# A mixture-of-experts loop: running each block through one more pipeline step, with paired semaphores for the weight loads

## The chip, the cores and the metric

The kernel runs on one core of a Trainium2 chip. The metric is the device time of one execution in microseconds (us), the median over several runs. The engines are TensorE (PE; its weight loads PEld), VectorE (DVE), ScalarE (ACT), GpSimd (POOL) and SyncE (SP). Sixteen DMA engines are shared by all queues of the core.

## The reference, cut to what matters

One layer of an encoder: a token mixing stage, then a mixture of experts for 1088 tokens of width 1024, then a layer norm. The change lies in the routed experts alone. Each token goes to 6 of 64 experts of width 256; the rows of an expert are cut into blocks of 128.

```python
def expert_block(args):
    tok, e = args
    xb = h_pad[tok]                                   # gather 128 token rows
    hid = jax.nn.silu(xb @ w_gate[e]) * (xb @ w_up[e])
    return hid @ w_down[e]

yb = lax.map(expert_block, (row_tok.reshape(n_blocks, MOE_BLOCK), block_e))
yb = yb.reshape(rows, d) * row_w[:, None]
return jax.ops.segment_sum(yb, row_tok, num_segments=t + 1)[:t]   # scatter-add
```

## The kernel before

The kernel has stages one after the other, each a block of instructions for every engine; a stage begins on all engines when the one before has ended on all. The stages of interest are `routing_stage`, which makes the tables of blocks and starts the first weight loads, and `expert_stage`, which runs the loop over the blocks. Here it runs 77 blocks (numbered from 0) for 64 experts, so most experts have one block and some have two. `final_stage`, the last layer norm, follows.

**One block.** POOL gathers up to 128 token rows from `tok` into `xg` (`gather`, L1754 index copy, L1757 DMA). PE transposes them into `p_tr` (`turn_x`, L1818). All products are made to full precision by splitting both operands into a high part (ACT copies it with rounding) and a low part (DVE subtracts): `x_h`/`x_l`, `up_h`/`up_l`, `dn_h`/`dn_l`, `hid_h`/`hid_l`, with three matmuls for each product. PE multiplies x with gate and up weights side by side into `p_gu` (`up`, 24 matmuls, L1799). ACT takes silu into `sg` (L1701), DVE multiplies with the up half and the routing weight into `hid` (`hidden`, L1848), PE transposes it (`turn_hid`, L1826), and PE multiplies it with the down weights into `p_dn` (`down`, 12 matmuls, L1811). ACT copies the product to `y` (`y_out`, L1706). POOL adds the 128 rows to `acc` in HBM with an indirect accumulating DMA (`scatter`, L1763 index copy, L1768 DMA).

**The order in the loop.** Every engine has its own hand-written order for the step of block n:

- PE: `up(n)`, `turn_x(n+1)`, `down(n-1)`, `turn_hid(n)`
- ACT: `silu(n)`, `x_high(n+1)`, half of the up weights' split for n+2, `hid_high(n)`, `y_out(n-1)`, `down_high(n)`, the other half of the split for n+2
- DVE: `hidden(n)`, `x_low(n+1)`, `up_low(n+2)` first half, `hid_low(n)`, `down_low(n)`, `up_low(n+2)` second half
- POOL: `gather(n+3)`, `scatter(n-1)`

Block 0 has a prologue: ACT and DVE split the up weights of blocks 0 and 1 there. ACT does those of block 0 before it comes to the gathered rows of block 0.

**Buffers.** `y`, `xg`, `x_h`, `up_h`, `dn_h` and their low parts have two places each. `y_out(n)` waits until scatter n-2 has landed, since it takes the same place in `y`. A scatter waits until the scatter before has landed, since both add to `acc`.

**Weights.** SP loads gate, up and down weights of each expert (1024 KB each) into 3 places for gate and up and 2 for down. A load waits for its place to be free (`up_l_done` or `dn_l_done`, L1651 and L1660), and for the load of the same kind of the expert before to have landed (L1654 and L1662), because each kind has one semaphore. The first 3 and 2 loads are issued in `routing_stage` (L1514, L1519), with the same waits.

Of the kernel before, what the change touches and what calls it, by code (L numbers as in the profile page):

```python
# [13 lines left out]
P = 128  # L14
# [25 lines left out]
DN_SLOTS = 2  # L40
SLOT_SETS = N_TILES + 1
# [1448 lines left out]
def routing_stage(nc, io, keep, rt):  # L1490

    with ExitStack() as ctx:
# [6 lines left out]
        whole, third, odd = (m.sb(n, [P, 1]) for n in ("whole", "third", "odd"))  # L1499
# [9 lines left out]
        def _(sp):  # L1509
            for e in range(UP_SLOTS):  # L1510
                for side, src, sem in ((0, io.w_gate, rt.gate_in), (1, io.w_up, rt.up_in)):
                    if e:
                        sp.wait_ge(sem, 16 * e)
                    sp.dma_start(rt.raw_up[:, e, side, :, :],  # L1514
                                 src[0, e].rearrange("(p k) n -> p k n", p=P)).then_inc(sem, 16)
                if e < DN_SLOTS:
                    if e:
                        sp.wait_ge(rt.down_in, 16 * e)
                    sp.dma_start(rt.raw_dn[:, e, :, :], io.w_down[0, e].rearrange("(p k) n -> p k n", p=P)).then_inc(  # L1519
                        rt.down_in, 16)  # L1520
# [17 lines left out]
        def _(pe):  # L1538
            pe.wait_ge(s_eo, 1)
            pe.transpose(pt[0:1, 0:P], eo[:, 0:1], keep.ident[:, :])  # L1540
            pe.transpose(pt[0:1, P:2 * P], third[:, 0:1], keep.ident[:, :])
            pe.transpose(pt[0:1, 2 * P:3 * P], odd[:, 0:1], keep.ident[:, :]).then_inc(s_t, 1)
# [5 lines left out]
        def _(v):  # L1548
# [21 lines left out]
            for slot, n, sem in ((third, UP_SLOTS, s_v), (odd, DN_SLOTS, s_eo)):  # L1570
# [3 lines left out]
                link(stt(out=slot[:, :], in0=whole[:, :], scalar=-float(n), in1=eo[:, :], op0=ALU.mult, op1=ALU.add), sem)  # L1574
            link(v.tensor_copy(rt.tab[0:1, 3, 0:NE], ends[0:1, :]))
            link(tt(evens[:, :], evens[:, :], ends[0:1, NE - 1:NE].to_broadcast([1, 64]), ALU.is_lt))
            link(v.reduce_sum(trip[:, :], evens[:, :], axis=mybir.AxisListType.X))
            link(ts(trip[:, :], trip[:, :], 2.0, None, ALU.mult))
            link(v.tensor_copy(rt.tab[0:1, 4, 0:1], trip[:, :]))
            v.wait_ge(s_t, 1)  # L1580
            link(v.tensor_copy(rt.tab[0:1, 0:3, 0:P], pt[0:1, 0:3 * P].rearrange("p (k n) -> p k n", k=3)))
# [6 lines left out]
def expert_stage(nc, io, keep, rt):  # L1588

    with ExitStack() as ctx:  # L1590
# [22 lines left out]
        gate_in, up_in, down_in = rt.gate_in, rt.up_in, rt.down_in  # L1613
# [5 lines left out]
        HEAD = 3  # L1619

        def wait(eng, sem, value):

            if not isinstance(value, int) or value > 0:
                eng.wait_ge(sem, value)

# [4 lines left out]
        def over_blocks(eng, body):  # L1630

            last = eng.value_load(rt.tab[0:1, 4, 0:1], min_val=N_EXP, max_val=P - 8)
            for n in range(HEAD):
                body(n, n % 2)
            with eng.Fori(2, last, 2) as b:
# [437 lines left out]
```

## Time and profile before

| | us |
|---|---|
| median of 3 runs | 1663.17 |
| lowest and highest | 1659.51, 1664.15 |
| the profiled execution | 1656.49 |
| its span, from the first to the last instruction | 1654.8 |

Over the span, PE is busy for 81%, DVE 67%, ACT 50%, POOL 46%. Such shares are means over stages with different limits. The change touches the stretch from 738 us to 1597 us of the span, and the step of one block is what has to be read. A wait in a view is the idle time of an engine before an instruction, with the one whose semaphore came last; such a wait costs time only when the engine that waits is the one that sets the pace.

### The profile page before, as it was taken

The numbers are of one execution on the slowest core, as the hardware profiler recorded it, in microseconds if no ns is written. First come the engines' busy times: TensorE is split into PE (matmuls) and PEld (weight loads), VectorE is DVE, ScalarE is ACT, GpSimd is POOL, SyncE is SP. The second block draws the span as 40 slices with busy tenths as digits, with TensorE's granted clock in tenths as the row PEclk, the third lists the DMA queues.
The fourth block names the chain that finished last, engine by engine and source line by source line (L and its number), as shares of the span: only waits on it lengthen the run. The fifth ranks groups of instructions, "written<-read, shape, count | busy, mean of one in ns | idle before, by whom it ended". The sixth has DMA issues, their size and how long they took to land. (4 is left out here: it accounts for less than half of the span.)

```text
span 1654.8 us, 22502 instructions
## 1 busy us (share of the span) xinstructions
PE 1337.8 (81%) x6080; PEld 1045.3 (63%) x6080; DVE 1105.0 (67%) x1480; ACT 834.8 (50%) x911; POOL 762.6 (46%) x811
## 2 busy tenths in 40 slices
PE   1397989879669999834999999999999988989920
PEld 1254656556357888723877787777777777778720
DVE  5930455262356777634888888788788777778858
ACT  2411101010543333204887887778777777778742
POOL 2477504410421433432566654566566334346634
PEclk9998989899879999866999999999999999999965
DMA  8223265272441221117888799989979999988643
GB/s 233 89 55 79 34 59 41 64 79 10 129 138 52 77 77 52 58 66 295 277 322 287 225 361 342 323 293 297 361 227 342 345 338 347 350 289 299 181 143 123
DMA packets 110606, 320.96 MB, mean 194 GB/s; under 512 B 30512, under 2 KB 61232, under 8 KB 85984
## 3 DMA queue, kind: packets, MB, share of 16 engines
q1 hardware_dynamic: 76256, 254.35, 46.3%
q0 software_dynamic: 27488, 63.16, 15.2%
q10 hardware_dynamic: 6816, 2.88, 0.9%
q8 instruction: 22, 0.36, 0.1%
q14 instruction: 24, 0.20, 0.1%
HBM read 282.87 MB, written 64.19 MB: 210 GB/s over the span
## 5 line engine op out<-in xcount | busy, mean ns | idle before, releaser
L1855 DVE TENSOR_TENSOR moe_up_l<-rt_raw_up,moe_up_h 128x2048 fp32r<-128x2048 f32 x158 | 361.3, 2288 | 44.3 <-ACT moe_up_h L1685 42.8
L1685 ACT ACTIVATE moe_up_h<-rt_raw_up 128x2048 fp32r x158 | 301.8, 1911 | 80.5 <-issue 62.7
L1768 POOL DMA_INDIRECT acc<-moe_y,moe_idx_s x77 | 152.2, 1976 | 282.6 <-DMA acc<-moe_y,moe_idx_s 258.7
L1799 PE MATMUL moe_p_gu<-moe_up_h,moe_x_h 128*128 128x512 f32 x616 | 252.1, 409 | 28.4 <-DVE moe_x_l L1864 28.4
L1876 DVE TENSOR_TENSOR moe_dn_l<-rt_raw_dn,moe_dn_h 128x2048 fp32r<-128x2048 f32 x77 | 176.7, 2295 | 105.4 <-ACT moe_dn_h L1726 105.4
L1799 PE MATMUL moe_p_gu<-moe_up_h,moe_x_l 128*128 128x512 f32 x616 | 244.3, 397 | 0.0
L1799 PE MATMUL moe_p_gu<-moe_up_l,moe_x_h 128*128 128x512 f32 x616 | 244.1, 396 | 0.0
L680 PE MATMUL mix_proj<-co_hT,co_win 128*128 128x384 f32 (+1 forms) x768 | 238.3, 472 | 6.5 <-PEq L102 6.5
L680 PEld LDWEIGHTS mix_proj<-co_hT,co_win 128*128 128x128 f32 x768 | 146.6, 192 | 94.6 <-issue 9.2
L1757 POOL DMA_INDIRECT moe_xg<-tok,moe_idx_g x80 | 139.0, 1737 | 63.6 <-POOL moe_idx_g L1754 63.6
L1726 ACT ACTIVATE moe_dn_h<-rt_raw_dn 128x2048 fp32r x77 | 148.3, 1926 | 22.4 <-DMA rt_raw_dn<-in_w_down_dram 11.9
L1799 PEld LDWEIGHTS moe_p_gu<-moe_up_h,moe_x_h 128*128 128x128 f32 x616 | 116.3, 189 | 63.8 <-DVE moe_x_l L1864 39.1
L1811 PE MATMUL moe_p_dn<-moe_dn_h,moe_hid_h 128*128 128x512 f32 x308 | 128.9, 419 | 28.2 <-DVE moe_dn_l L1876 28.2
L1799 PEld LDWEIGHTS moe_p_gu<-moe_up_h,moe_x_l 128*128 128x128 f32 x616 | 116.2, 189 | 28.2
L1799 PEld LDWEIGHTS moe_p_gu<-moe_up_l,moe_x_h 128*128 128x128 f32 x616 | 116.4, 189 | 24.8
L1811 PE MATMUL moe_p_dn<-moe_dn_h,moe_hid_l 128*128 128x512 f32 x308 | 121.8, 396 | 0.0
L1811 PE MATMUL moe_p_dn<-moe_dn_l,moe_hid_h 128*128 128x512 f32 x308 | 120.7, 392 | 0.0
L1754 POOL COPY moe_idx_g<-rt_idx 128x1 int32 (+1 forms) x80 | 105.5, 1319 | 19.8 <-PE moe_p_tr L1818 18.8
L1706 ACT ACTIVATE moe_y<-moe_p_dn 128x1024 f32<-128x1024 f32 x77 | 79.0, 1026 | 52.2 <-DMA acc<-moe_y,moe_idx_s 46.7
L1864 DVE TENSOR_TENSOR moe_x_l<-moe_p_tr,moe_x_h 128x512 fp32r<-128x512 f32 x156 | 100.0, 683 | 4.4 <-ACT moe_x_h L1712 4.2
L1763 POOL COPY moe_idx_s<-rt_idx 128x1 int32 (+1 forms) x77 | 94.1, 1222 | 17.7 <-ACT moe_y L1706 17.4
L1712 ACT ACTIVATE moe_x_h<-moe_p_tr 128x512 fp32r<-128x512 f32 x156 | 84.7, 596 | 32.5 <-PE moe_p_tr L1818 31.2
(399 smaller groups left out, 2314.6 us busy)
## 6 DMA issues: line engine op xcount, KB each, us to landing
rt_raw_up<-in_w_gate_dram SPq DMA_DIRECT2D x64, 1024.0 KB
rt_raw_up<-in_w_up_dram SPq DMA_DIRECT2D x64, 1024.0 KB
rt_raw_dn<-in_w_down_dram SPq DMA_DIRECT2D x64, 1024.0 KB
co_win<-in_w_in_dram SPq DMA_DIRECT2D x16, 512.0 KB
resid<-trunk_x SPq DMA_DIRECT2D x9, 512.0 KB, 2.6
proj_res<-resid SPq DMA_DIRECT2D x9, 512.0 KB
tok<-proj_x POOLq DMA_DIRECT2D x9, 512.0 KB
acc<-proj_x POOLq DMA_DIRECT2D x9, 512.0 KB
```

The source lines that it names most:

```text
L680: mm = pe.matmul(proj[:, pn % 3, 0:ln], win[:, i % RING, k, :], hT[:, k, lo:lo + ln], start=(k == 0), stop=(k == KD - 1))
L1685: act.activation(up_h[:, par, half, :, :], raw_up[:, bass.ds(slot, 1), half, :, :].rearrange("p a k n -> p (a k) n"), ACT.Copy).then_inc(u ...
L1726: act.activation(dn_h[:, par, :, :], raw_dn[:, bass.ds(slot, 1), :, :].rearrange("p a k n -> p (a k) n"), ACT.Copy).then_inc(dn_h_done, 1)
L1754: pool.tensor_copy(idx_g[:, par:par + 1], rt.idx[:, at(n)]).then_inc(index_g, 1)
L1757: pool.indirect_dma_start(out=xg[:, par, :], out_offset=None, in_=io.tok, in_offset=bass.IndirectOffsetOnAxis(ap=idx_g[:, par:par + 1], ax ...
L1763: pool.tensor_copy(idx_s[:, par:par + 1], rt.idx[:, at(n)]).then_inc(index_s, 1)
L1768: pool.indirect_dma_start(out=io.acc, in_=y[:, par, :], in_offset=None, out_offset=bass.IndirectOffsetOnAxis(ap=idx_s[:, par:par + 1], axi ...
L1799: mm = pe.matmul(p_gu[:, par, :].rearrange("p (a n) -> p a n", a=2), x, w, start=(i == 0), stop=(i == len(terms) - 1))
L1811: mm = pe.matmul(p_dn[:, h, :], a, w, start=(i == 0), stop=(i == len(terms) - 1))
L1855: low = tt(up_l[:, par, half, :, :], raw_up[:, bass.ds(slot, 1), half, :, :].rearrange("p a k n -> p (a k) n"), up_h[:, par, half, :, :].b ...
L1864: low = tt(x_l[:, par, 4 * h:4 * h + 4, :], p_tr[:, h, :].rearrange("p (k t) -> p k t", k=4), x_h[:, par, 4 * h:4 * h + 4, :].bitcast(F32) ...
L1876: tt(dn_l[:, par, :, :], raw_dn[:, bass.ds(slot, 1), :, :].rearrange("p a k n -> p (a k) n"), dn_h[:, par, :, :].bitcast(F32), ALU.subtrac ...
```

## The change

Each engine's order is stretched by one block on both sides. x is gathered, transposed and split two blocks ahead of its product, and the tail of a block (transposing `hid`, the down product, the scatter) comes one block later:

- PE: `up(n)`, `turn_hid(n-1)`, `turn_x(n+2)`, `down(n-2)`
- ACT: `silu(n)`, `hid_high(n-1)`, `x_high(n+2)`, half of the split for n+2, `down_high(n-1)`, `y_out(n-2)`, the other half for n+2
- DVE: `hidden(n)`, `hid_low(n-1)`, `x_low(n+2)`, `up_low(n+2)` first half, `down_low(n-1)`, `up_low(n+2)` second half
- POOL: `gather(n+4)`, `scatter(n-2)`

The last two steps are written out and leave out the work on blocks that do not exist. The weights' semaphores become one pair for gate and up together and one pair for down, by the parity of the expert, so a load waits for the landing of the expert two before. The first loads lose most of their waits. ACT waits for both semaphores of a pair, and reads two counts from the table, which gets one more row; `routing_stage` gets three small DVE instructions and one transpose more for them. The numbers of places in all buffers, the one `acc` and the waits of the scatters stay.

```diff
         def _(sp):
+            sp.sem_inc(rt.up_in[1], 32)
+            sp.sem_inc(rt.down_in[1], 16)
             for e in range(UP_SLOTS):
-                for side, src, sem in ((0, io.w_gate, rt.gate_in), (1, io.w_up, rt.up_in)):
-                    if e:
-                        sp.wait_ge(sem, 16 * e)
+                if e >= 2:
+                    sp.wait_ge(rt.up_in[e % 2], 32 * (e // 2) + 32 * (e % 2))
+                for side, src in enumerate((io.w_gate, io.w_up)):
...
-            def gate_up(e, slot, until):
+            def gate_up(e, slot, odd, until):
                 wait(sp, up_l_done, until)
                 sp.sem_inc(sp_go, 1)
-                for half, src, sem in ((0, w_g, gate_in), (1, w_u, up_in)):
-                    wait(sp, sem, e * 16)
-                    sp.sem_inc(sp_go, 1)
+                wait(sp, up_in[odd], e * 16 + 16 * odd)
+                sp.sem_inc(sp_go, 1)
+                for half, src in enumerate((w_g, w_u)):
...
+        def arrivals(eng, n):
+
+            top = 8 * N_EXP + 16
+            return [eng.value_load(rt.tab[0:1, k, at(n)], min_val=16, max_val=top) for k in (IN0, IN1)]
...
             def up_high_first(n, par):
-                e, slot = entry(act, 0, n, N_EXP - 1), entry(act, 1, n, UP_SLOTS - 1)
+                in0, in1 = arrivals(act, n)
+                slot = entry(act, THIRD, n, UP_SLOTS - 1)
                 wait(act, up_done, n - 1)
-                wait(act, gate_in, e * 16 + 16)
-                wait(act, up_in, e * 16 + 16)
+                wait(act, up_in[0], in0 * 2)
+                act.sem_inc(act_go, 1)
+                wait(act, up_in[1], in1 * 2)
...
-            def body(n, par):
-                first = isinstance(n, int) and n == 0
-                if first:
+            def body(n, par, more):
+                if isinstance(n, int) and n == 0:
                     for k in range(2):
+                        x_high(k, k)
                         up_high(k, k, up_high_first(k, k), 1)
-                        if k == 0:
-                            x_high(0, 0)
                 silu(n, par)
-                x_high(n + 1, 1 - par)
-                slot = up_high_first(n + 2, par)
-                hid_high(n, par)
-                if not first:
-                    y_out(n - 1, 1 - par)
-                down_high(n, par)
-                up_high(n + 2, par, slot, 1)
+                if known(n, 1):
+                    hid_high(n - 1, 1 - par)
+                if more:
+                    x_high(n + 2, par)
+                    slot = up_high_first(n + 2, par)
+                if known(n, 1):
+                    down_high(n - 1, 1 - par)
+                if known(n, 2):
+                    y_out(n - 2, par)
+                if more:
+                    up_high(n + 2, par, slot, 1)
...
-                gather(n + 3, 1 - par)
-                if not first:
-                    scatter(n - 1, 1 - par)
+                if more:
+                    gather(n + 4, par)
+                if known(n, 2):
+                    scatter(n - 2, par)
...
-                if first:
+            def body(n, par, more):
+                if isinstance(n, int) and n == 0:
                     turn_x(0, 0)
+                    turn_x(1, 1)
                 up(n, par)
-                turn_x(n + 1, 1 - par)
-                if not first:
-                    down(n - 1, 1 - par)
-                turn_hid(n, par)
-            last = over_blocks(pe, body)
-            down(last + 0, 0)
+                if known(n, 1):
+                    turn_hid(n - 1, 1 - par)
+                if more:
+                    turn_x(n + 2, par)
+                if known(n, 2):
+                    down(n - 2, par)
+            second, last = over_blocks(pe, body)
+            turn_hid(last, 0)
+            down(second, 1)
+            down(last, 0)
```

## Rows read from the trace of the kernel before

**Rows 1.** Windows: busy us of each engine (instructions), PEclk, DMA share, GB/s.

```profile
776.00:870.00 94.00, 88.74 (x424) 72.40 (x422) 79.67 (x66) 76.64 (x76) 51.43 (x35) 1.00 0.81 286
...
1290.00:1480.00 190.00, 169.78 (x779) 135.71 (x778) 146.59 (x120) 140.63 (x136) 75.88 (x69) 1.00 0.97 342
1480.00:1576.00 96.00, 91.56 (x438) 75.01 (x437) 81.41 (x65) 78.46 (x76) 64.12 (x41) 1.00 0.72 220
```

**Rows 2.** Waits, 745 to 1600 us: who waited for whom, us, times, longest.

```profile
PE moe_p_gu L1799 <- DVE moe_x_l L1864: 28.4, 55, 2.0
...
PE moe_p_dn L1811 <- DVE moe_dn_l L1876: 28.2, 35, 6.1
...
POOL moe_idx_s L1763 <- ACT moe_y L1706: 17.4, 11, 4.4
```

**Rows 3.** Timeline of PE: the first up product of two successive blocks.

```profile
1001.17 0.50 PE L1799 MATMUL moe_p_gu<-moe_up_h,moe_x_h 128*128 128x512 f32 x1 [0.28 <-DVE moe_x_l L1864]
...
1010.73 0.50 PE L1799 MATMUL moe_p_gu<-moe_up_h,moe_x_h 128*128 128x512 f32 x1
```

**Rows 4.** Source line of the scatter: durations, first and last start; waits of it.

```profile
L1768 POOL DMA_INDIRECT acc<-moe_y,moe_idx_s x77: 1579/1607/3655, 792.2 to 1592.0; - x77
...
  DMA acc<-moe_y,moe_idx_s: 258.7, 63
...
  ACT moe_y L1706: 46.7, 33
```

**Rows 5.** Timeline of ACT and POOL, in the stretch at DMA share 0.97.

```profile
1332.75 1.03 ACT L1706 ACTIVATE moe_y<-moe_p_dn 128x1024 f32<-128x1024 f32 x1 [1.41 <-DMA acc<-moe_y,moe_idx_s]
1333.53 1.61 POOL L1768 DMA_INDIRECT acc<-moe_y,moe_idx_s  x1 [5.92 <-DMA acc<-moe_y,moe_idx_s]
1343.81 1.03 ACT L1706 ACTIVATE moe_y<-moe_p_dn 128x1024 f32<-128x1024 f32 x1 [1.48 <-DMA acc<-moe_y,moe_idx_s]
1344.61 1.60 POOL L1768 DMA_INDIRECT acc<-moe_y,moe_idx_s  x1 [5.99 <-DMA acc<-moe_y,moe_idx_s]
```

**Rows 6.** Timeline of POOL, at the start of the stretch at DMA share 0.72.

```profile
1479.95 1.60 POOL L1768 DMA_INDIRECT acc<-moe_y,moe_idx_s  x1 [6.33 <-DMA acc<-moe_y,moe_idx_s]
...
1486.88 1.80 POOL L1768 DMA_INDIRECT acc<-moe_y,moe_idx_s  x1 [1.84 <-DMA acc<-moe_y,moe_idx_s]
```

**Rows 7.** Timeline of POOL, second scatter and two late ones: the index copies' waits.

```profile
800.60 1.23 POOL L1763 COPY moe_idx_s<-rt_idx 128x1 int32<-128x1 int32 x1 [2.14 <-ACT moe_y L1706]
...
1571.16 1.13 POOL L1763 COPY moe_idx_s<-rt_idx 128x1 int32 x1 [2.52 <-ACT moe_y L1706]
...
1580.91 1.13 POOL L1763 COPY moe_idx_s<-rt_idx 128x1 int32 x1 [1.56 <-ACT moe_y L1706]
```

**Rows 8.** Timeline of all engines, from the end of routing to the first y.

```profile
752.00 0.29 DVE L1585 COPY rt_wgt<-route_pw 128x128 f32<-128x128 f32 x1
...
754.76 0.33 SPq L1514 DMA_DIRECT2D rt_raw_up<-in_w_up_dram  x1
756.01 1.80 POOL L1782 MEMSET moe_xg<- 128x2048 f32 x1 [11.36 <-POOLq L102]
758.08 3.71 ACT L1685 ACTIVATE moe_up_h<-rt_raw_up 128x2048 fp32r x2 [46.84 <-issue]
...
764.05 1.97 PE L1818 MATMUL moe_p_tr<-keep_ident,moe_xg 128*128 128x128 f32 x8 [12.26 <-DMA moe_xg<-tok,moe_idx_g]
...
789.08 1.02 ACT L1706 ACTIVATE moe_y<-moe_p_dn 128x1024 f32<-128x1024 f32 x1
...
799.52 1.02 ACT L1706 ACTIVATE moe_y<-moe_p_dn 128x1024 f32<-128x1024 f32 x1
```

**Rows 9.** Page, group of the down weights' split: xcount, busy, mean ns, idle before.

```profile
L1726 ACT ACTIVATE moe_dn_h<-rt_raw_dn 128x2048 fp32r x77 | 148.3, 1926 | 22.4 <-DMA rt_raw_dn<-in_w_down_dram 11.9
```

**Rows 10.** Waits of SP's queue, 755 to 1600 us.

```profile
SPq L1651 <- DVE moe_up_l L1855: 254.5, 58, 16.6
...
SPq L1654 <- DMA rt_raw_up<-in_w_up_dram: 77.6, 35, 3.8
```

More of the change, by code:

```diff
@@ L1624, in wait, with known @@
                 eng.wait_ge(sem, value)
+        def known(n, first):
+            return not isinstance(n, int) or n >= first
         def dma_count(n, par):
@@ L1630, in over_blocks @@
         def over_blocks(eng, body):
-            last = eng.value_load(rt.tab[0:1, 4, 0:1], min_val=N_EXP, max_val=P - 8)
+            early = eng.value_load(rt.tab[0:1, TRIP, 0:1], min_val=N_EXP - BEFORE, max_val=P - 8 - BEFORE)
             for n in range(HEAD):
-                body(n, n % 2)
-            with eng.Fori(2, last, 2) as b:
+                body(n, n % 2, True)
+            with eng.Fori(HEAD - 1, early + (BEFORE - 2), 2) as b:
                 for u in (1, 2):
-                    body(b + u, u % 2)
-            return last
+                    body(b + u, u % 2, True)
+            body(early + (BEFORE - 1), 1, False)
+            body(early + BEFORE, 0, False)
+            return early + (BEFORE - 1), early + BEFORE
         def at(n):
@@ L1771, in scatter @@
                                         compute_op=ALU.add).then_inc(added[par], 16)
-            def body(n, par):
-                first = isinstance(n, int) and n == 0
-                if first:
-                    gather(0, 0)
-                    gather(1, 1)
-                    gather(2, 0)
-                gather(n + 3, 1 - par)
-                if not first:
-                    scatter(n - 1, 1 - par)
+            def body(n, par, more):
+                if isinstance(n, int) and n == 0:
+                    for k in range(4):
+                        gather(k, k % 2)
+                if more:
+                    gather(n + 4, par)
+                if known(n, 2):
+                    scatter(n - 2, par)
             pool.memset(xg[:, :, :], 0.0).then_inc(zeroed, 1)
             pool.wait_ge(zeroed, 1)
-            last = over_blocks(pool, body)
-            scatter(last + 0, 0)
+            second, last = over_blocks(pool, body)
+            scatter(second, 1)
+            scatter(last, 0)
+            wait(pool, added[1], dma_count(second, 1))
             wait(pool, added[0], dma_count(last, 0))
+            wait(pool, gathered[1], dma_count(second + 2, 1))
             wait(pool, gathered[0], dma_count(last + 2, 0))
-            wait(pool, gathered[1], dma_count(last + 3, 1))
         @block.tensor
```

113 lines of the change are left out of this document (64 added, 49 removed).

## The prediction

> **What bounds the kernel now.** I read the windows first, to see which stretch the change touches and which engines are full in it. The expert loop takes some 800 us, and in it PE is busy for 94% (88.74 of 94 us), 89% and 95% of three stretches, always at a granted clock of 1.00, which is the upper of its two levels [rows 1]. On this view PE is the bound, and the list of waits offers the change its food: PE waits 28.4 us for `x_l` and 28.2 us for `dn_l` [rows 2], together 7% of the loop. Both are latencies of a chain PE, ACT, DVE, PE inside one block, and one more block of distance removes them.
>
> How short is a block then? Two successive first up products stand 9.56 us apart where PE waits next to nothing [rows 3]. That is PE's floor.
>
> Then I looked at who stands at the end of the loop. The scatters start from 792.2 to 1592.0 us, 77 of them, so 76 steps of 799.8 / 76 = 10.52 us, and before 63 of the 77 POOL sat idle until the scatter before had landed [rows 4]. The reader should see that this is not a harmless idle time of a side engine. It is a chain: a scatter starts, lands, and lets the next one start. In the stretch at DMA share 0.97 it can be followed: `y` is written at 1332.75 on the landing of one scatter, which also lets the next start at 1333.53; that one lands at 1343.81, where the following `y` starts, and the next scatter starts at 1344.61 [rows 5]. So a scatter takes 1343.81 - 1333.53 = 10.28 us to land and 0.80 us pass to the next: 11.08 us per block, 1.5 us above PE's floor. There the chain holds back ACT (1.41 and 1.48 us before `y`), and through it everything else. Where the DMA engines are less busy, two scatters can stand 6.93 us apart [rows 6]. Over the loop ACT was held 33 times, 46.7 us [rows 4].
>
> The opposite wait, POOL's for a `y` that is not there yet, is 17.4 us in 11 cases [rows 2]. That is the most that the chain of scatters loses to late compute: 2% of it. A chain that is busy for 98% sets the pace, whatever the busy share of PE. PE's waits for x and down weights are largely time that it would otherwise have spent waiting for the chain.
>
> **The change part by part.** I cost it on the chain: first scatter, 76 steps, end.
>
> *The scatter and its buffers.* POOL's order (gather, scatter), the one `acc`, the wait of a scatter for the landing before it, the two places of `y`: all stay. No step of the chain gets a shorter instruction: 0. Bounds for a step, by the nearest rows: 6.93 us [rows 6] and 11.08 us [rows 5].
>
> *PE, ACT and DVE reordered.* This takes up to 28.4 + 28.2 us of PE's waits away [rows 2]. It gives the chain only what it loses to late `y`, at most 17.4 us. A wait for `y` counts only where the scatter before has landed already, which is so at the second scatter and in the tail: 2.14, 2.52 and 1.56 us [rows 7]. I take -6 us; bounds 0 and -17.
>
> *The first scatter.* Here the change costs. In the old order the first `y` was made in the step of block 1, at 789.08; the second, one step later, at 799.52 [rows 8]. The new order makes the first `y` in the step of block 2, hence at 799.52, and behind `down_high` in place of before it: that instruction takes 1.93 us, with 22.4 / 77 = 0.29 us of idle time before it in the mean [rows 9], +2.2. So it comes at 801.7, and the scatter 3.15 us after (792.2 - 789.08) as before: 805, against 792.2. That is +13 us. The start of block 2 itself I take as unmoved, with a bound of 3 us to each side, since two things there cancel. The stage opens earlier: it opened 0.92 us after SP's last issue in routing had run (754.76 + 0.33 to 756.01), and without those waits it opens as long after DVE's last copy (752.29), at 753.2: -2.8 us [rows 8]. And the start of block 0 is less covered: ACT split the first up weights at 758.08, in 3.71 us, under cover of the first gather, until 764.05; now it comes to them after the x of block 0, so they stand bare. That is +3.7 us for block 0, and the next two blocks take some of it back, as x for them is ready early.
>
> *Weight loads.* Gate and up of an expert go out together, and up to two experts can be in flight. But SP waits 254.5 us for `up_l` to free a place and 77.6 us for the landing of an up load [rows 10]; the places are as many as before, so most loads go out when they did. ACT is not short of weights, so nothing is gained there: 0. What does move is the compute: it runs about one block further ahead of the scatters, so one block's weights less compete with them by the end. One scatter of 6.93 in place of 11.08 us: -4 us; bounds 0 and -8.
>
> *Added instructions.* The three DVE instructions and the transpose in routing lie under the wait for the lists (DVE's last two copies wait for them): 0. The second count and wait on ACT, twice a block, I bound by once more the 0.29 us of idle time before a split [rows 9], 0.6 us a block; in the chain's stretches 1.41 us of waiting cover them [rows 5]. Without this cover they would stand on an ACT that is busy for 82% (76.64 of 94 us) [rows 1], and queued behind them are the splits that DVE and then PE wait for; that would matter only if the first rival below holds. The tail loses two useless splits of up weights; the last scatter is set by the one before it: 0.
>
> Sum: +13 - 6 - 4 = +3 us on the profiled execution's 1656.5, so 1659.5; it lies 6.7 us below the median of 1663.17, and a change of +3 there gives 1666. With the low bounds 10 - 17 - 8 = -15, with the high ones 16 - 0 - 0 = +16.
>
> The Trainium skill ("DMA: Bandwidth & Descriptors", section on the anatomy of one DMA on the GpSimd path) gives a DMA from GpSimd about 2.0 us and its bytes at 436 GB/s. By that an estimate for the 128 rows of 4 KB is 3.2 us, the chain would step in 4 us and bind nothing, and the sum would be that of the first rival below. This trace has 10.28 us for the landing [rows 5], so I go by the measured one.
>
> **The rivals.** *PE sets the pace (faster).* If a scatter's landing is no fixed cost but stretches because compute is late (its gather stands before it in the same queue), a faster PE shortens it. All 76 steps at 9.56: 76 x (10.52 - 9.56) = -73, with the first scatter's +13: -60 us, 1603. Against it: the 63 waits for a landing, and a DMA share of 0.97 in 190 us [rows 1, 4]. For it: the share is only 0.81 and 0.72 in other stretches, and steps of 6.93 exist. Half-way cases are the likelier ones: -10 to -30. It decides from three scatters at 6.93 in place of 11.08, -12 us, which brings the sum to -9. Chance 0.22.
>
> *More weights in flight slow the scatters (slower).* Both loads of an expert go out at once and meet the scatter more often. Each further scatter at 11.08 in place of 6.93 costs 4.15 us; five of 76 make +21, with the sum 1687. It decides from one, as the sum is then +7. The skill's page named above, section on queues and rings, says that a DMA engine takes turns between the queues that have work; then a longer weight queue alone would not slow a scatter, which keeps this chance small. Chance 0.16.
>
> *The loads do not get deeper at all.* The places rule, as SP's waits say; the rest of the change goes its way and the time is within 2 us of the kernel before, 1664. Chance 0.10.
>
> **How the numbers follow.** A measurement of this kernel can tell about 0.3%, 5 us. The forecast, the chain as it was with a first scatter that is later and waits that are given back, has 0.52: of this 0.08 falls below -5 us, 0.30 within, 0.14 above. Faster: 0.08 + 0.22 = 0.30. Same: 0.30 + 0.10 = 0.40. Slower: 0.14 + 0.16 = 0.30. The forecast's own range is 1648 to 1679. For 8 in 10 over all cases I go from 1646, which leaves out the larger part of the first rival, to 1682, which leaves out the end of the second.
>
> **What would show it.** Right: the first scatter at about 805, POOL's waits for `y` nearly gone, its waits for a landing in more than 63 cases, ACT held by scatters far longer than 46.7 us, PE's waits for `x_l` and `dn_l` gone but others in their place, the step at 1300 to 1470 us still 11.1. The chain would end at about 1595. Wrong: steps of the scatters clearly below 10.5 in the mean (first rival), or above (second); a first scatter below 800 would show that I mis-sized the start.

## The result, and the profile after

The changed kernel takes 1673.99 us (median of 11 runs, 1666.11 to 1677.94), the kernel before 1658.09 us (11 runs, 1652.97 to 1664.15): a ratio of 1.0085, with a 95% interval of 1.0064 to 1.0105. It is slower, by some 16 us; the forecast was 3 us slower. The profiled execution took 1667.75 us, its span is 1666.0 us.

The scatters of the changed kernel first (source line of the scatter; these answer to [rows 4]):

```profile
L1795 POOL DMA_INDIRECT acc<-moe_y,moe_idx_s x77: 1564/1607/3358, 802.3 to 1603.4; - x77
...
  DMA acc<-moe_y,moe_idx_s: 230.6, 66
```

The mean step is (1603.4 - 802.3) / 76 = 10.54 us, against 10.52 before. So the loop runs at the pace that it had, and nearly the whole loss is that it starts later. The absolute 802.3 hides part of it: in this execution the earlier stages were 7.0 us shorter, as the first gate load of `routing_stage` was issued at 731.40 and not at 738.41. (In the executions profiled below this load lies anywhere from 731.40 to 740.59, so I count from it.) From that load to the first scatter it is 70.9 us, against 53.8 before: +17.1.

Two lines of the kernel before that this rests on, its first gate load and its first up product:

```profile
738.41 0.33 SPq L1514 DMA_DIRECT2D rt_raw_up<-in_w_gate_dram  x1
...
768.03 0.80 PE L1799 MATMUL moe_p_gu<-moe_up_h,moe_x_h 128*128 128x512 f32 x1 [2.01 <-DVE moe_x_l L1864]
```

The start in the timeline of all engines of the changed kernel (it answers to [rows 8]):

```profile
731.40 0.33 SPq L1517 DMA_DIRECT2D rt_raw_up<-in_w_gate_dram  x1
...
746.54 1.80 POOL L1808 MEMSET moe_xg<- 128x2048 f32 x1 [8.92 <-POOLq L103]
...
756.17 1.97 PE L1846 MATMUL moe_p_tr<-keep_ident,moe_xg 128*128 128x128 f32 x8 [11.16 <-DMA moe_xg<-tok,moe_idx_g]
758.17 1.08 ACT L1731 ACTIVATE moe_x_h<-moe_p_tr 128x512 fp32r<-128x512 f32 x2 [53.59 <-PE moe_p_tr L1846]
760.22 3.71 ACT L1702 ACTIVATE moe_up_h<-rt_raw_up 128x2048 fp32r x2 [0.95 <-issue]
...
762.28 4.50 DVE L1887 TENSOR_TENSOR moe_up_l<-rt_raw_up,moe_up_h 128x2048 fp32r<-128x2048 f32 x2 [2.19 <-ACT moe_up_h L1702]
...
766.93 0.76 PE L1827 MATMUL moe_p_gu<-moe_up_h,moe_x_h 128*128 128x512 f32 x1 [4.74 <-DVE moe_up_l L1887]
...
798.52 1.01 ACT L1725 ACTIVATE moe_y<-moe_p_dn 128x1024 f32<-128x1024 f32 x1
```

The stage opens 15.14 us after the first gate load (746.54), 2.5 us sooner than before. But from there to the first up product it is 20.39 us, against 768.03 - 756.01 = 12.02: x, then ACT's split, then DVE's, one behind the other, and PE waits for the last of them.

The list of waits, 745 to 1640 us (engine, line, released by: us, times, longest), has the rows that answer to [rows 2]:

```profile
ACT moe_up_h L1702 <- DMA rt_raw_up<-in_w_up_dram: 100.9, 44, 4.0
...
PE moe_p_tr L1846 <- DMA moe_xg<-tok,moe_idx_g: 37.4, 17, 11.2
...
PE moe_p_dn L1839 <- DVE moe_dn_l L1908: 35.1, 24, 3.7
...
POOL moe_idx_s L1790 <- ACT moe_y L1725: 16.6, 7, 4.4
...
ACT moe_y L1725 <- DMA acc<-moe_y,moe_idx_s: 9.1, 8, 2.6
```

PE's wait for `x_l` is gone, that for `dn_l` has grown, and that for the gather has doubled (18.4 us in 7 cases before). ACT is hardly held by scatters any more (9.1 us, was 46.7) and stands waiting for up weights instead. This wait is real in part: by the loads' semaphore counts in the trace, of 108.9 us of idle time ahead of the up splits from 900 to 1500 us, 68 us (25 cases) passed before the load had landed. In the kernel before there is no such case in that stretch. SP's queue in the same stretch, answering to [rows 10], now waits for `dn_l` above all, and for no landing of a load:

```profile
SPq L1676 <- DVE moe_dn_l L1908: 543.3, 62, 19.3
SPq L1667 <- DVE moe_up_l L1887: 83.0, 23, 19.5
```

The windows ([rows 1]; columns: PE, PEld, DVE, ACT, POOL busy, granted clock, DMA share, GB/s) show the same DMA-full stretch, and a PE about as busy as before. (The granted clock, 1.00 there before, has a mean of 0.96 now. The mean step of the loop is that of before, so I lay no loss to it; it was not tested by itself.)

```profile
776.00:870.00 94.00, 90.56 (x427) 74.42 (x425) 81.10 (x66) 75.40 (x75) 48.22 (x31) 0.98 0.81 287
...
1290.00:1480.00 190.00, 169.69 (x773) 137.94 (x771) 145.02 (x119) 134.74 (x132) 109.36 (x69) 0.96 0.96 342
```

### The profile page after: what moved, and what is told of

The parts are those of the page before. It is cut to its first block and busy times, and to the rows that moved or that the text cites. A ratio compares the mean times of both kernels' runs of the same rounds, so it can differ in the third digit from the quotient of the medians.

```text
span 1666.0 us, 23027 instructions
## 1 busy us (share of the span) xinstructions
PE 1345.1 (81%) x6073; PEld 1055.8 (63%) x6073; DVE 1096.0 (66%) x1477; ACT 813.9 (49%) x905; POOL 809.2 (49%) x809
## 5 line engine op out<-in xcount | busy, mean ns | idle before, releaser
L1887 DVE TENSOR_TENSOR moe_up_l<-rt_raw_up,moe_up_h 128x2048 fp32r<-128x2048 f32 x154 | 352.9, 2293 | 148.7 <-ACT moe_up_h L1702 148.4
L1702 ACT ACTIVATE moe_up_h<-rt_raw_up 128x2048 fp32r x154 | 294.1, 1912 | 136.2 <-DMA rt_raw_up<-in_w_up_dram 100.9
L1795 POOL DMA_INDIRECT acc<-moe_y,moe_idx_s x77 | 141.0, 1831 | 246.6 <-DMA acc<-moe_y,moe_idx_s 230.6
L1827 PE MATMUL moe_p_gu<-moe_up_h,moe_x_h 128*128 128x512 f32 x616 | 245.0, 398 | 7.2 <-DVE moe_up_l L1887 4.7
L1784 POOL DMA_INDIRECT moe_xg<-tok,moe_idx_g x79 | 174.0, 2203 | 63.8 <-POOL moe_idx_g L1781 36.6
L1839 PE MATMUL moe_p_dn<-moe_dn_h,moe_hid_h 128*128 128x512 f32 x308 | 135.2, 439 | 36.6 <-DVE moe_dn_l L1908 35.1
L1781 POOL COPY moe_idx_g<-rt_idx 128x1 int32 (+1 forms) x79 | 128.7, 1629 | 29.5 <-PE moe_p_tr L1846 28.6
L1839 PE MATMUL moe_p_dn<-moe_dn_l,moe_hid_h 128*128 128x512 f32 x308 | 127.1, 413 | 0.0
L1846 PE MATMUL moe_p_tr<-keep_ident,moe_xg 128*128 128x128 f32 x616 | 87.6, 287 | 39.6 <-DMA moe_xg<-tok,moe_idx_g 37.4
L1846 PEld LDWEIGHTS moe_p_tr<-keep_ident,moe_xg 128*128 128x128 f32 x616 | 78.0, 195 | 44.3 <-DMA moe_xg<-tok,moe_idx_g 41.5
```

Source lines behind the costliest of these rows:

```text
L1702: act.activation(up_h[:, par, half, :, :], raw_up[:, bass.ds(slot, 1), half, :, :].rearrange("p a k n -> p (a k) n"), ACT.Copy).then_inc(u ...
L1781: pool.tensor_copy(idx_g[:, par:par + 1], rt.idx[:, at(n)]).then_inc(index_g, 1)
L1784: pool.indirect_dma_start(out=xg[:, par, :], out_offset=None, in_=io.tok, in_offset=bass.IndirectOffsetOnAxis(ap=idx_g[:, par:par + 1], ax ...
L1795: pool.indirect_dma_start(out=io.acc, in_=y[:, par, :], in_offset=None, out_offset=bass.IndirectOffsetOnAxis(ap=idx_s[:, par:par + 1], axi ...
L1827: mm = pe.matmul(p_gu[:, par, :].rearrange("p (a n) -> p a n", a=2), x, w, start=(i == 0), stop=(i == len(terms) - 1))
L1839: mm = pe.matmul(p_dn[:, h, :], a, w, start=(i == 0), stop=(i == len(terms) - 1))
```

## The experiments

Two theories stood at first. **A:** the chain of scatters is the floor, and the kernel is slower because the first scatter is late. **B:** SP issues the down load of expert e-3 ahead of gate and up of e and now waits for a place for it, so up weights come late and set the pace. **C** and **D** came with the results: paired loads put more weights in flight and lengthen landings (C), or the second count and wait that pairing needs cost time on ACT (D).

All runs in one table. Each ratio is to the kernel before on the same chip (above 1 is slower); the last three columns are worked out from the first gate load and the scatters of the profiled execution.

| kernel | ratio (95% interval) | first load to first scatter, us | mean step, us | first load to last scatter, us |
|---|---|---|---|---|
| before | 1 | 53.8 | 10.52 | 853.6 |
| changed | 1.0085 (1.0064 to 1.0105) | 70.9 | 10.54 | 872.0 |
| e1_swap | 1.0197 (1.0164 to 1.0231) | 70.8 | 10.64 | 879.1 |
| e2_front | 1.0113 (1.0077 to 1.0148) | 60.8 | 10.75 | 878.1 |
| e3_back | 1.0120 (1.0087 to 1.0152) | 68.0 | 10.65 | 877.3 |
| e4_deep | 1.0104 (1.0076 to 1.0132) | 68.4 | 10.55 | 870.4 |
| e5_sems | 1.0121 (1.0092 to 1.0150) | 53.7 | 10.81 | 875.5 |
| e6_front_old | 1.0021 (1.0003 to 1.0038) | 59.5 | 10.57 | 862.7 |
| e7_two_acc_before | 0.9903 (0.9879 to 0.9927) | 53.4 | 10.37 | 841.8 |
| e8_two_acc_after | 0.9871 (0.9846 to 0.9895) | 70.2 | 10.06 | 834.5 |
| e9_act_waits | 1.0120 (1.0088 to 1.0152) | 54.6 | 10.77 | 873.2 |
| e10_late_start | 1.0117 (1.0080 to 1.0154) | 73.4 | 10.55 | 875.0 |
| e11_start_order | 1.0085 (1.0054 to 1.0116) | 67.9 | 10.60 | 873.7 |
| e12_two_acc_whole | 0.9992 (0.9974 to 1.0009) | 70.8 | 10.06 | 835.7 |

**Up weights ahead of down weights (e1_swap).** The changed kernel, where SP issues gate and up of e before the down load of e-3:

```diff
+                gate_up(e, e % UP_SLOTS, e % 2, ends(e - UP_SLOTS))
                 if e >= AHEAD:
                     down(e - UP_SLOTS, (e - UP_SLOTS) % 2, ends(e - AHEAD))
-                gate_up(e, e % UP_SLOTS, e % 2, ends(e - UP_SLOTS))
```

> The changed kernel with one exchange in SP's queue: for each expert the gate and up loads are issued ahead of the down load of the expert three before, not behind it. Theory A (the chain of scatters with a later start: one scatter lands, then the next starts, 10.5 us a step, and it only starts later now): the first scatter and the mean step stay, the time stays within 5 us of the changed kernel (about 1674), even though ACT's 100.9 us of waiting for up weights fall below 30 us. Theory B (SP's queue holds back the up loads behind a down load whose place now comes free a block later, and the loop runs at the pace of late weights): the time falls by 10 us or more, to 1658 to 1664, and the mean step below 10.4 us.

ACT's wait for the up weights shrinks to a third of the 100.9 us:

```profile
ACT moe_up_h L1702 <- DMA rt_raw_up<-in_w_up_dram: 33.4, 27, 1.8
```

The time rises all the same, to 1692.6 us, 1.1% above the changed kernel by the two ratios. B falls in this form: the wait for up weights went, and the pace did not rise. But A's number, the time of the changed kernel within 5 us, is missed as well. What the exchange costs was not found; PE's wait for the gather grew with it, to 69.2 us in 33 cases. (The profiled execution, 1680.4 us, is the shortest of its runs, so the row of the table shows less than the ratio.)

**Each half of the order by itself (e2_front, e3_back), and both with the old semaphores (e4_deep).** e2 has x two blocks ahead and the old tail, e3 the later tail and x as before, both with paired semaphores; e4 has the changed order with one semaphore for each kind of load. The cuts are against the changed kernel; e4's loads on SP go back in the same way.

```diff
 # e2_front, PE
                 up(n, par)
-                if known(n, 1):
-                    turn_hid(n - 1, 1 - par)
                 if more:
                     turn_x(n + 2, par)
-                if known(n, 2):
-                    down(n - 2, par)
+                if known(n, 1):
+                    down(n - 1, 1 - par)
+                turn_hid(n, par)
 # e3_back, PE
-                if more:
-                    turn_x(n + 2, par)
+                if more or par:
+                    turn_x(n + 1, 1 - par)
 # e4_deep, ACT
-                wait(act, up_in[0], in0 * 2)
-                act.sem_inc(act_go, 1)
-                wait(act, up_in[1], in1 * 2)
+                wait(act, gate_in, e * 16 + 16)
+                wait(act, up_in, e * 16 + 16)
```

> Only the front is a block deeper (x gathered, transposed and split two blocks ahead, written-out last steps, paired semaphores); the tail of a block is where it was before the change. Theory A: the first scatter comes about 10 us sooner than in the changed kernel, steps of 10.5 us, so about 1660 to 1665, within 5 us of the kernel before. Theory B: the down places come free as early as before, so SP holds nothing back and the time is that of the kernel before or below, 1650 to 1658, with ACT waiting under 30 us for up weights.

> Only the tail of a block is a block later (hid transposed, down product and scatter one step later), x is one block ahead as before the change. Theory A: the first scatter about 10 us later than before the change, mean step 10.5 us, 1667 to 1672. Theory B: SP holds back the up loads as in the changed kernel, about 1672, and ACT waits 80 us or more for up weights.

> The changed order of the loop on both sides, with the old semaphores (one each for gate, up and down, loads one after the other). Theory A: about 2 to 3 us above the changed kernel (the stage opens later, as SP waits in routing), 1675 to 1677. Theory B: the up loads are held back by the same queue and besides by the landing of the load before: 1680 or more. If the paired semaphores are what costs, it is below 1665.

e2 is the miss that mattered. Its first scatter came 10 us sooner than in the changed kernel, and nothing of it reached the end: the step rose to 10.75 us. A alone cannot say why. e3 is a miss too: 1681.58 us, 10 us above what either theory gave, with a late first scatter (+14.2 us) and a longer step (10.65). e4 has the changed order, a late first scatter (+14.6 us) and the step of before: A's picture, and a loss without any pairing. (Its time, 1679.15 us, lies between A's 1675 to 1677 and B's 1680; the step decides.)

**The semaphores alone (e5_sems), and the front without them (e6_front_old).** Both cuts are against the kernel before.

```diff
 # e5_sems: the order of before, with the change's loads and waits
-                wait(act, gate_in, e * 16 + 16)
-                wait(act, up_in, e * 16 + 16)
+                wait(act, up_in[0], in0 * 2)
+                act.sem_inc(act_go, 1)
+                wait(act, up_in[1], in1 * 2)
 # e6_front_old: the kernel before, with
-                x_high(n + 1, 1 - par)
+                if more:
+                    x_high(n + 2, par)
```

> The kernel before with the paired semaphores alone (SP's loads, the extra table row, ACT's two waits); the order of the blocks is the old one. Theory A (the chain of scatters sets the pace, and the change is slower because its first scatter starts later and one block's compute leaves the end of the chain unshortened): nothing of that is here, the first scatter stays near 792 us of the span or comes 2 to 3 us sooner, and the time is that of before within 5 us. Theory C (the paired loads put more weights in flight at once, and each landing of a scatter gets longer): the mean step rises from 10.52 us towards 10.6 to 10.7 and the time is 8 to 15 us above before.

> The kernel before with x gathered, turned and split two blocks ahead, the tail as before and the old semaphores: it stands beside the same edit on the paired semaphores (1.0113 times before, mean step 10.75 us). Theory C (paired loads): without them the step falls back to about 10.55 and the time is that of before within 5 us, perhaps 3 us faster. Theory A': the deeper front end itself costs (x of block 0 and 1 stands before the weights in the start, and a block's x in place of useful work in the step): the time stays 10 to 18 us above before.

Pairing alone costs 20 us in the old order, where A had it within 5 us. There is no late start in it, the step is longer: 10.81 us. Without pairing the deeper front costs next to nothing (+0.2%, against +1.1% in e2). So pairing lengthens the step, and C and D both say so.

**Only the second count and wait on ACT (e9_act_waits).** The kernel before, its loads untouched; ACT reads the count twice. Ahead of an up split (the cut below) it waits as often as before, for gate and for up, so what is added is the second read and a semaphore increment between the two waits. Ahead of a down split there is one wait more as well, which is satisfied already. The change adds the same in the same places.

```diff
+                again = entry(act, 0, n, N_EXP - 1)
                 wait(act, up_done, n - 1)
                 wait(act, gate_in, e * 16 + 16)
-                wait(act, up_in, e * 16 + 16)
+                act.sem_inc(act_go, 1)
+                wait(act, up_in, again * 16 + 16)
                 act.sem_inc(act_go, 1)
```

> The kernel before, where ACT ahead of each first split of the up weights and of each split of the down weights reads a second count from the table and makes a second wait that is satisfied already; SP's loads, their semaphores and the order are as before. Theory D (the paired semaphores cost their time on ACT: in the run with them alone the idle time ahead of the first split rose from about 0.3 to 0.6 us to 1.0 to 1.4 us, and ahead of the down split likewise, about 1 us a block on an engine that every block passes through): the idle time ahead of the splits rises by 0.6 us or more a block, the mean step goes from 10.5 to 10.7 or 10.8 us, and the time is 12 to 22 us above before. Theory C (the cost is more weights in flight at once, which lengthens the landings of the scatters): within 4 us of before.

It is as slow as e5, 1.0120 and 1.0121. One row shows it at the start, ACT's first split of block 2's up weights in the kernel before and in e9:

```profile
778.21 1.92 ACT L1685 ACTIVATE moe_up_h<-rt_raw_up 128x2048 fp32r x1 [0.28 <-issue]
...
779.33 1.92 ACT L1685 ACTIVATE moe_up_h<-rt_raw_up 128x2048 fp32r x1 [0.96 <-issue]
```

ACT's groups from 900 to 1500 us show it for the loop (busy us, mean ns | idle before, by releaser). Before:

```profile
L1685 ACT ACTIVATE moe_up_h<-rt_raw_up 128x2048 fp32r x113 | 216.0, 1912 | 23.7 <-DMA rt_raw_up<-in_w_up_dram 10.5 <-issue 10.0 <-DMA rt_raw_up<-in_w_gate_dram 3.0
L1726 ACT ACTIVATE moe_dn_h<-rt_raw_dn 128x2048 fp32r x56 | 107.9, 1926 | 18.6 <-DMA rt_raw_dn<-in_w_down_dram 10.5 <-issue 8.1
...
L1706 ACT ACTIVATE moe_y<-moe_p_dn 128x1024 f32<-128x1024 f32 x57 | 58.5, 1026 | 43.7 <-DMA acc<-moe_y,moe_idx_s 43.6
L1718 ACT ACTIVATE moe_hid_h<-moe_p_ht 128x256 fp32r<-128x256 f32 x57 | 21.4, 375 | 12.3 <-PE moe_p_ht L1826 12.3
L1701 ACT ACTIVATE moe_sg<-moe_p_gu 128x256 f32<-128x256 f32 x56 | 20.9, 373 | 16.9 <-PE moe_p_gu L1799 16.9
```

e9_act_waits:

```profile
L1685 ACT ACTIVATE moe_up_h<-rt_raw_up 128x2048 fp32r x110 | 209.9, 1908 | 59.0 <-DMA rt_raw_up<-in_w_up_dram 30.9 <-issue 23.3 <-DMA rt_raw_up<-in_w_gate_dram 4.6
L1731 ACT ACTIVATE moe_dn_h<-rt_raw_dn 128x2048 fp32r x55 | 105.7, 1923 | 37.9 <-DMA rt_raw_dn<-in_w_down_dram 26.3 <-issue 11.5
...
L1708 ACT ACTIVATE moe_y<-moe_p_dn 128x1024 f32<-128x1024 f32 x55 | 56.3, 1023 | 15.4 <-DMA acc<-moe_y,moe_idx_s 15.2
L1703 ACT ACTIVATE moe_sg<-moe_p_gu 128x256 f32<-128x256 f32 x55 | 20.6, 374 | 6.0 <-PE moe_p_gu L1804 5.1
L1720 ACT ACTIVATE moe_hid_h<-moe_p_ht 128x256 fp32r<-128x256 f32 x55 | 20.3, 368 | 6.8 <-PE moe_p_ht L1831 6.6
```

Read them as a budget per block. Idle ahead of the two splits: (23.7 + 18.6) / 57 = 0.74 us before, (59.0 + 37.9) / 55 = 1.76 here, +1.02 (of it +0.66 ahead of the up split and +0.36 ahead of the down split). What ACT had to spare ahead of `y`, `sg` and `hid_h`: (43.7 + 12.3 + 16.9) / 57 = 1.28 us before, (15.4 + 6.0 + 6.8) / 55 = 0.51 here, 0.77 used up. The rest, 1.02 - 0.77 = 0.25 us, is about the growth of the step (10.77 - 10.52); the one group left out, `x_h`, has 0.33 us before and 0.38 here. e5, with the same waits and the paired loads, shows the same idle, (60.0 + 38.3) / 55 = 1.79:

```profile
L1700 ACT ACTIVATE moe_up_h<-rt_raw_up 128x2048 fp32r x111 | 211.8, 1908 | 60.0 <-DMA rt_raw_up<-in_w_up_dram 31.3 <-issue 26.3 <-DMA rt_raw_up<-in_w_gate_dram 2.4
L1746 ACT ACTIVATE moe_dn_h<-rt_raw_dn 128x2048 fp32r x55 | 105.6, 1921 | 38.3 <-DMA rt_raw_dn<-in_w_down_dram 24.9 <-issue 13.3
```

The name of a DMA as releaser misleads here: in e9 no load was changed, and by the loads' semaphore counts in the traces each load that a split of this stretch needed had landed some 4 us or more before ACT came free, in e9 and in e5. D holds, and C is not needed. The rule of the Trainium skill that the prediction weighed against C ("DMA: Bandwidth & Descriptors", section on queues, rings and completion order: an engine takes turns between the queues that have work) is not contradicted: the median landing of a scatter over the loop is 10.4 us in e5 and 10.3 in e9 (10.6 and 10.3 from 1290 to 1480 us).

**Only a late start (e10_late_start).** The kernel before, with ACT splitting half of block 0's up weights eleven times more.

```diff
+                if isinstance(n, int) and n == 0:
+                    for k in range(11):
+                        act.activation(up_h[:, par, 0, :, :],
+                                       raw_up[:, bass.ds(slot, 1), 0, :, :].rearrange("p a k n -> p (a k) n"),
+                                       ACT.Copy).then_inc(late, 1)
+                        act.wait_ge(late, k + 1)
                 up_high(n, par, slot, 0)
```

> The kernel before, with ACT splitting the first half of block 0's up weights eleven times more, one after the other, so that the first scatter starts some 17 us later, as it does in the changed kernel when counted from the first weight load; nothing else differs. Theory A (a late first scatter is passed through to the end, since the loop has no slack to give it back): 14 to 18 us above before, with the mean step within 0.05 us of 10.5. Rival (the chain has slack, a late start is made good by shorter steps): 0 to 6 us above before.

The first scatter comes 73.4 - 53.8 = 19.6 us later, and the median is 19.8 us above before (1679.58 and 1659.74). The step is (1611.0 - 809.4) / 76 = 10.55:

```profile
L1775 POOL DMA_INDIRECT acc<-moe_y,moe_idx_s x77: 1580/1607/3627, 809.4 to 1611.0; - x77
```

A late first scatter is passed through whole. (The eleven splits took some 20 us where I had reckoned 17; that is why the time lies above A's 14 to 18.)

**The old order of the start in the changed kernel (e11_start_order).**

```diff
                     for k in range(2):
-                        x_high(k, k)
                         up_high(k, k, up_high_first(k, k), 1)
+                        x_high(k, k)
```

> The changed kernel with one thing put back: ACT and DVE split the up weights of block 0 and 1 ahead of the x of the same block in the start, so that the weights' split lies under the first gather again. Theory A (late start): the first up product and the first scatter come 3 to 5 us sooner, counted from the opening of the stage, and the time is 3 to 5 us below the changed kernel, 1.0055 to 1.0065 times before. Rival (the start doesn't matter): the time is that of the changed kernel within 2 us.

No gain shows: 1.0085, as the changed kernel, with an interval that still holds A's 1.0055 to 1.0065. The first scatter did come 3.0 us sooner (67.9 us from the first load, was 70.9), but the step was 10.60 in this execution and the last scatter no sooner; at this size the runs decide nothing. The splits of block 0 went back under the first gather, and yet the first up product came 19.6 us after the opening, where 3 to 5 us less than 20.39 were expected. The timeline shows why:

```profile
758.50 0.18 POOL L1781 COPY moe_idx_g<-rt_idx 128x1 int32<-128x1 int32 x1 [0.92 <-POOL moe_xg L1808]
...
760.56 4.49 DVE L1887 TENSOR_TENSOR moe_up_l<-rt_raw_up,moe_up_h 128x2048 fp32r<-128x2048 f32 x2 [5.80 <-ACT moe_up_h L1702]
760.58 2.31 POOL L1781 COPY moe_idx_g<-rt_idx 128x1 int32<-128x1 int32 x1
763.69 2.26 POOL L1784 DMA_INDIRECT moe_xg<-tok,moe_idx_g  x1 [0.80 <-POOL moe_idx_g L1781]
...
773.74 1.97 PE L1846 MATMUL moe_p_tr<-keep_ident,moe_xg 128*128 128x128 f32 x8 [6.44 <-DMA moe_xg<-tok,moe_idx_g]
```

PE turns x of block 1 ahead of the first up product, so it now waits for the second gather, and that one was issued late: POOL's index copy took 2.31 us instead of 0.18 while DVE's split ran. (The Trainium skill, "SBUF — State Buffer", section on the two separate sides, says that VectorE and GpSimd share a pair of ports as an exclusive lock; this row agrees.) The wait moved from the weights to the second gather.

**Two accumulators (e7, e8).** Scatters of odd blocks add to a second tensor that is set up like the first and not read in the end, so the contribution of odd blocks is left out; a scatter waits for the one two before. On the kernel before (e7) and on the changed one (e8):

```diff
-                wait(pool, added[1 - par], dma_count(n - 1, 1 - par) if not isinstance(n, int) or n else 0)
+                wait(pool, added[par], dma_count(n - 2, par) if not isinstance(n, int) else 16 * (n // 2))
-                pool.indirect_dma_start(out=io.acc, in_=y[:, par, :], in_offset=None,
+                pool.indirect_dma_start(out=(io.acc2 if par else io.acc), in_=y[:, par, :], in_offset=None,
```

> The kernel before with two accumulators: the scatters of odd blocks add to a second tensor, set up like the first and not read at the end (so the contribution of odd blocks is left out of the output), and a scatter waits for the landing of the one two before in place of the one before. Theory A (the chain of landings sets the pace): the landings overlap, POOL's waits for a landing nearly vanish, the step falls from 10.52 us towards PE's 9.6 to 10, and the time is 35 to 70 us below before. Theory B' (PE, ACT and the weights set the pace and the chain only follows): less than 10 us below before.

> The changed kernel with the same two accumulators (the contribution of odd blocks is left out of the output). Theory A: with the chain gone the deeper pipeline gets what it was short of, PE's waits of 28 us each for x and for the down weights; the step falls to 9.6 to 9.8 us and the time is 45 to 75 us below the changed kernel, and at or below the kernel before with two accumulators. Theory B' (late up weights and the chain PE, ACT, DVE set the pace): less than 10 us below the changed kernel, and still some 10 us above the kernel before with two accumulators.

Neither theory's number is met. The chain was a bound, but not the only one: the step falls to 10.37 and 10.06 us, not to PE's 9.56. Scatters from 1290 to 1480 us, source line, with two accumulators: (1469.4 - 1288.2) / 16 = 11.33 us a step in e7

```profile
L1769 POOL DMA_INDIRECT acc<-moe_y,moe_idx_s x17: 1602/1605/3591, 1288.2 to 1469.4; - x17
DMA to landing us min/median/max: 10.1/10.3/12.5
```

and with one, in the kernel before, (1479.9 - 1288.5) / 17 = 11.26 us:

```profile
L1768 POOL DMA_INDIRECT acc<-moe_y,moe_idx_s x18: 1602/1605/2684, 1288.5 to 1479.9; - x18
```

The windows of e7, the same stretch below and an earlier one above:

```profile
900.00:1100.00 200.00, 194.09 (x909) 159.11 (x908) 171.35 (x139) 161.39 (x158) 121.40 (x79) 0.98 0.92 317
1290.00:1480.00 190.00, 168.86 (x776) 136.13 (x776) 145.93 (x119) 135.12 (x135) 97.83 (x68) 0.99 0.98 340
```

At a DMA share of 0.98 the step stays where it was although no scatter waits for the one before: there the DMA engines are full (340 GB/s, 342 before), and the 10.28 us of a landing are a sign of it, not the cause. In e7 a scatter mostly lands within the step there; in e8 the median landing, 12.4 us, is longer than the step, so scatters do overlap, and the step is (1473.1 - 1293.3) / 16 = 11.24 us, against (1474.3 - 1291.3) / 16 = 11.44 in the changed kernel:

```profile
L1796 POOL DMA_INDIRECT acc<-moe_y,moe_idx_s x17: 1790/3165/3246, 1293.3 to 1473.1; - x17
...
DMA to landing us min/median/max: 10.9/12.4/13.3
```

Where the DMA engines are less full (0.92), PE takes over (194.09 of 200 us). And the deeper order is worth something only here: from first to last scatter e8 is 24 us shorter than e7 (764.3 and 788.4 us), of which its late start takes 17 back (70.2 and 53.4 us); the intervals of the two ratios overlap.

**Two accumulators made whole (e12_two_acc_whole).** The changed kernel; the second tensor is filled with zeros in the first stage, and the last stage loads both and adds them.

```diff
+            for i in range(N_TILES):
+                act.dma_start(x2[:, i, :], io.acc2[i * P:(i + 1) * P, :]).then_inc(s_x[i], 16)
             act.dma_start(lng[:, :], io.ln2_g[0].partition_broadcast(P)).then_inc(s_ln, 16)
...
-                v.wait_ge(s_x[i], 16)
+                v.wait_ge(s_x[i], 32)
+                link(v.tensor_tensor(x[:, i, :], x[:, i, :], x2[:, i, :], ALU.add))
```

> The changed kernel with two accumulators, made whole: the second one is filled with zeros in the first stage, the scatters of odd blocks add to it, and the last stage loads both and adds them on DVE (one more addition of 128 x 1024 a tile, 1.2 us each; the addition of the layer norm's offset moves from POOL to DVE, where it no longer holds DVE up). From the run with two accumulators that left out the odd blocks (0.9871 times before, 21 us): the loop gives the same step of about 10.06 us, the last stage gets 3 to 10 us longer, and the time is 10 to 18 us below before, 0.989 to 0.994 times. If the loading of the second accumulator in the last stage is not hidden, another 10 us are lost and the time is that of before within 5 us.

1652.57 us: 0.9% better than the changed kernel by the two ratios (0.9992 / 1.0085), but no better than the one before. The loop kept its step of 10.06 us. From the last scatter to the end it takes 1653.6 - 1571.2 = 82.4 us against 62.8 before. In its last stage (groups by line):

```profile
L2000 DVE TENSOR_TENSOR final_x<-final_x 128x1024 f32<-128x1024 f32 x9 | 11.0, 1219 | 20.0 <-DMA final_x<-acc 20.0
L1995 DVE TENSOR_TENSOR final_x<-final_x,final_lng 128x1024 f32<-128x1024 f32 x9 | 10.6, 1183 | 16.8 <-DMA final_lnb<-in_ln_b_dram 15.5 <-ACT final_x L1978 1.3
```

The largest new piece is DVE's wait of 15.5 us for the norm's offset, whose load I had put behind the nine loads of the second accumulator. Another order of these loads was not tried, so that this kernel could beat both stays open.

## Why the prediction came out as it did

The direction of the sum was right, its place too: no gain in the loop's pace, a loss at its start. The size was 3 us where some 16 were measured. In the profiled executions the loss from the first load to the last scatter is 18.4 us; of what the sum lacks of it, some 4 us come from the first scatter (+17.1 for +13) and some 11 from two gains that did not come. The time lies inside the range, but where the high bounds had it (16 - 0 - 0), and the forecast's likeliest outcome was a change within 5 us; so the middle of the forecast was not met.

- *The first scatter, "+13 us".* Right mechanism, too small: +17.1 from the first load. The opening was costed well (-2.8, measured -2.5), and from the first up product to the first scatter it was +11.2 where I had 12.6. The start of block 0 was the mis-sized term: I took +3.7, ACT's bare split, with some of it taken back, and from the opening to the first up product it grew from 12.02 to 20.39 us, +8.4. I left out that DVE's split (4.50 us) comes bare behind ACT's first half, and that ACT's two counts take 0.95 us there, where e4 has 0.30. Another 1.6 us is the first gather, which landed later (PE turns x 9.63 us after the opening, 8.04 before). e10 shows, on the kernel before, that a late start reaches the end.
- *"-6 us" for waits given back and "-4 us" for a contended scatter less.* Neither came: the mean step is 10.54 for 10.52, and the 76 steps took 801.1 - 799.8 = +1.3 us in place of -10. POOL still waited 16.6 us for `y`, 7 times, where I had expected nearly nothing.
- *Added instructions, "0".* The step that named the cover was right in form: 1.41 us of ACT's waiting hide the second count and wait, "0.6 us a block". The cost is 1.02 us a block (e9), and the cover ahead of `y` was thinner in the mean (43.7 / 57 = 0.77 us) than in the rows that I had picked [rows 5]. In the old order, with what ACT could spare elsewhere, 0.25 us a block stood bare, 19 us in all, although the first rival, on which I had made a bare cost depend, did not hold. In the changed order it does not show in the step, 10.54 with the pairs and 10.55 without (e4). Read so, the deeper order bought back what its own semaphores cost, and nothing more; with one semaphore a kind it had nothing to buy back, and e4 is as slow. This is a reading of four means: in the deeper order, count and paired loads were not taken apart.

| ratio to before (mean step) | one count on ACT, loads of a kind one by one | two counts, paired loads |
|---|---|---|
| order of before | 1 (10.52) | 1.0121 (10.81) |
| deeper order | 1.0104 (10.55) | 1.0085 (10.54) |

- *"ACT held by scatters far longer than 46.7 us."* Wrong: 9.1 us. ACT's idle time went to its own weights and counts ahead of the splits instead. The landing waits in more than 63 cases (66), `x_l` gone with other waits in its place, and an about unchanged pace in the DMA-full stretch were right (scatters from 1290 to 1480 us: 11.44 us a step, 11.26 before); `dn_l` did not go.
- *The rivals.* PE did not set the pace. More weights in flight, the slower rival, had the sign but not the mechanism: e9 has the same loss without them. That loads do not get deeper was right as to places (SP waits for places alone now), not as to the time.
- *"A chain that is busy for 98% sets the pace."* Half right. It denies the deeper order its gain: with two accumulators the loop is 37 us shorter in e8 (764.3 against 801.1 us between the first and the last scatter). In the stretch where I had followed it link by link it is not the cause; the full DMA engines are.

Open: which of the added instructions costs on ACT was not separated, but a further wait is not needed for it, as the up splits have none and lost the more (+0.66 us). That pairing costs the front alone its step (10.75 in e2, 10.57 in e6) fits ACT's budget but was not traced block by block.

## What to carry to other kernels

Deepening a pipeline moves the first result back by a block on a resource that then runs without slack, so cost the start first: list every instruction that the new order leaves bare there, on all engines. A second count is not free even where nothing has to be waited for; set what it takes on the engine that issues it against the spare time of that engine per block, not against one favourable stretch. And test a chain by letting its links overlap before calling it the floor: where the step does not move, look at what fills the links.

## What the runs showed of the hardware

- A second table read and a semaphore increment ahead of two ACT instructions a block, with a satisfied wait more at one of them, took 1.02 us a block (e9), and the profile books 61.8 of the 96.9 us of idle time there as a wait for DMAs that had landed at least 4.0 us before.
- POOL's 128x1 index copy took 0.18 us, and 2.31 us beside DVE's 128x2048 subtraction (e11).
- Scatters that overlap gave no clearly shorter step where the DMA engines are full: 11.33 us in e7 at a DMA share of 0.98, 11.24 in e8 at 0.96, against 11.26 and 11.44 us with one accumulator at 0.97 and 0.96.
